# The sixteen tiles of the first MLP modulation block in the arena's eight places, at pieces 21 to 37 instead of 22 to 53

**Profile.** The page is one execution under the profiler, slowest core; times in us unless marked ns, Lnnn a source line. Parts: engine busy times, 40 slices in busy tenths (PEclk is TensorE's granted clock), DMA queues, the critical chain, the costliest instruction groups (busy, mean ns, idle before and its releaser), DMA issues.

```text
span 2398.6 us, 29297 instructions
## 1 busy us (share of the span) xinstructions
PE 2312.1 (96%) x11145; PEld 1904.2 (79%) x11145; DVE 1703.1 (71%) x2050; ACT 1133.2 (47%) x1576; POOL 19.2 (1%) x52
## 2 busy tenths in 40 slices
PE   3799999999999999999999999999999999999998
PEld 3687788878888888888878787887888888888887
DVE  7986788889877887887768667776675455455455
ACT  3253445455534434434446445465553443443453
POOL 1000000000000000000000000000000000000000
PEclk9699999999999999999999999999999999999999
DMA  9989977889988899989878897575787666666653
GB/s 366 384 270 365 356 262 229 295 278 370 332 299 296 295 319 318 319 316 301 302 233 279 286 343 250 158 253 179 249 270 220 184 188 189 192 186 193 188 188 124
DMA packets 321075, 637.08 MB, mean 266 GB/s; under 512 B 21068, under 2 KB 43048, under 8 KB 320552
## 3 DMA queue, kind: packets, MB, share of 16 engines
q1 hardware_dynamic: 314432, 625.49, 78.1%
q10 hardware_dynamic: 6504, 9.72, 1.2%
HBM read 633.00 MB, written 2.13 MB: 265 GB/s over the span
## 4 chain that ended last, share of the span: by engine, by line
PE 86%; DVE 7%; DMA 3%; issue 2%; ACT 1%; SPq 0%; POOL 0%; ACTq 0%; DVEq 0%; POOLq 0%
PE acc L1776 18%; PE acc L1778 18%; PE acc L1777 18%; PE pair L1776 7%; PE pair L1778 7%; PE pair L1777 7%; DVE ada_acc L1236 3%; PE bank_T L1638 2%; DVE w_lo L1306 1%; DMA arena<-in_ada_w 1%; PE acc L1800 1%; PE pair L1827 1%; PE bank_O L1638 1%; DMA cw_raw<-in_nsa_cmp_v_w 1%; PE pair L1835 1%
## 5 line engine op out<-in xcount | busy, mean ns | idle before, releaser
L1306 DVE TENSOR_TENSOR w_lo<-w_raw,w_hi 128x1024 fp32r<-128x1024 f32 (+3 forms) x764 | 905.8, 1190 | 385.9 <-ACT w_hi L799 384.9
L799 ACT ACTIVATE w_hi<-w_raw 128x1024 fp32r<-128x1024 f32 (+3 forms) x764 | 783.8, 1031 | 693.8 <-PE acc L1778 434.7
L1776 PE MATMUL acc<-w_hi,hT_hi 128*128 128x512 f32 (+3 forms) x1536 | 607.5, 396 | 15.7 <-DVE hT_lo L1421 8.2
L1778 PE MATMUL acc<-w_lo,hT_hi 128*128 128x512 f32 (+3 forms) x1536 | 589.1, 384 | 0.0
L1777 PE MATMUL acc<-w_hi,hT_lo 128*128 128x512 f32 (+3 forms) x1536 | 587.7, 383 | 0.0
L1236 DVE SCALAR_TENSOR_TENSOR ada_acc<-w_raw,silu_c,ada_acc 128x1024 f32<-128x1024 f32 x285 | 364.4, 1279 | 0.5 <-DVE small L1387 0.2
L1776 PEld LDWEIGHTS acc<-w_hi,hT_hi 128*128 128x128 f32 x1536 | 291.3, 190 | 85.2 <-issue 14.9
L1778 PEld LDWEIGHTS acc<-w_lo,hT_hi 128*128 128x128 f32 x1536 | 290.6, 189 | 56.0
L1777 PEld LDWEIGHTS acc<-w_hi,hT_lo 128*128 128x128 f32 x1536 | 291.9, 190 | 50.0 <-issue 0.5
L1776 PE MATMUL acc<-w_hi,uT_hi 128*128 128x512 f32 (+1 forms) x656 | 256.3, 391 | 0.0
L1778 PE MATMUL acc<-w_lo,uT_hi 128*128 128x512 f32 (+1 forms) x656 | 254.6, 388 | 0.0
(11 more groups left out here) (253 smaller groups left out, 1907.7 us busy)
## 6 DMA issues: line engine op xcount, KB each, us to landing
w_raw<-in_mlp_w SPq DMA_DIRECT2D x512, 512.0 KB, 4.7
w_raw<-in_ada_w SPq DMA_DIRECT2D x320, 512.0 KB, 5.7
w_raw<-in_w_in SPq DMA_DIRECT2D x112, 512.0 KB, 5.0
arena<-in_ada_w SPq DMA_DIRECT2D x64, 512.0 KB, 11.0
w_raw<-in_w_out SPq DMA_DIRECT2D x64, 512.0 KB, 5.5
cw_raw<-in_nsa_cmp_k_w SPq DMA_DIRECT2D x32, 512.0 KB, 6.7
cw_raw<-in_nsa_cmp_v_w SPq DMA_DIRECT2D x32, 512.0 KB, 7.0
w_raw<-in_w_in SPq DMA_DIRECT2D x16, 388.0 KB, 6.4
```

Source lines behind the costliest of these rows:

```text
L799: a.activation(w_hi[:, at % RING, :, 0:n], w_raw[:, i % RAW, :, 0:n], ACT.Copy).then_inc(hi_done, 1)
L1306: v.tensor_tensor(w_lo[:, at % RING, :, 0:n], w_raw[:, RING_NO["lo", Q] % RAW, :, 0:n], w_hi[:, at % RING, :, 0:n].bitcast(F32), ALU.subtr ...
L1776: pe.matmul(o, st_hi[:, kt + k, tok], wh, start=first and k == 0, stop=False)
L1778: mm = pe.matmul(o, st_hi[:, kt + k, tok], wl, start=False, stop=last and k == 1)
```

**Starting point.**

| | before |
|---|---|
| median of 3 runs (lowest to highest) | 2399.65 us (2398.88 to 2400.06) |
| profiled execution | 2400.43 us, its span 2398.6 us |
| busy share of TensorE, VectorE, ScalarE | 96%, 71%, 47% |
| mean granted clock of TensorE | 0.987 of full speed |
| read from memory | 633 MB, 265 GB/s over the span |

**Task.**

```
c_act = silu(c)
mod = c_act @ ada_w + ada_b                    # (1, 12288)
sh_a, sc_a, gt_a, sh_m, sc_m, gt_m = split(mod, 6)
h = rms_norm(x, norm_mix) * (1 + sc_a) + sh_a
cq, ckv, kr, ... = split(h @ w_in)             # three attention mixers in parallel
x = x + gt_a * (concat(normed mixers) @ w_out)
h = rms_norm(x, norm_mlp) * (1 + sc_m) + sh_m
x = x + gt_m * (square(relu(h @ mlp_w1)) @ mlp_w2)
```

**Patch.** All 16 tiles of block (0, "M", 0), numbers 64 to 79, are loaded into the arena's places instead of the ring `w_raw`, and `block_at` gets pieces 21 to 37 instead of 22 to 53. The places are given by a list, `FIRST_SLOT`: tiles 64 to 66 take places 5, 6 and 7, the next five 0 to 4, the next five 0 to 4 again, the last three 0 to 2. `FIRST_BEFORE` names the tile that had the place before, for whose use SP waits; `FIRST_USE` counts the uses of a place for the landing semaphore. In `LOADS` the new tiles are ranked no earlier than `lo` of piece 18.

```
-        block_at(0, "M", 0, 22, 53, "adaM0")
+        block_at(0, "M", 0, 21, 37, "adaM0")
...
-FIRST_TILES = 64
+FIRST_TILES = 80
+FIRST_SLOT = [n % FIRST_RING for n in range(64)] + [5, 6, 7] + list(range(5)) * 2 + [0, 1, 2]
+FIRST_USE = [FIRST_SLOT[:n].count(FIRST_SLOT[n]) for n in range(FIRST_TILES)]
+FIRST_BEFORE = [max([k for k in range(n) if FIRST_SLOT[k] == FIRST_SLOT[n]], default=None) for n in range(FIRST_TILES)]
...
-    LOADS.append((DVE_AT["ada", n - FIRST_RING] if n >= FIRST_RING else -1, DVE_AT["ada", n], "ada", n))
+    free = DVE_AT["ada", FIRST_BEFORE[n]] if n >= FIRST_RING else -1
+    if n >= 64:
+        free = max(free, DVE_AT["lo", 18])
+    LOADS.append((free, DVE_AT["ada", n], "ada", n))
...
                 if n < FIRST_TILES:
+                    slot = FIRST_SLOT[n]
                     if n >= FIRST_RING:
-                        sp.wait_ge(ada_used, n - FIRST_RING + 1)
-                    sp.dma_start(first_raw[:, n % FIRST_RING, :].rearrange("p (s d) -> p s d", s=2), src
-                                 ).then_inc(first_landed[n % FIRST_RING], 16)
+                        sp.wait_ge(ada_used, FIRST_BEFORE[n] + 1)
+                    sp.dma_start(first_raw[:, slot, :].rearrange("p (s d) -> p s d", s=2), src
+                                 ).then_inc(first_landed[slot], 16)
...
-                    raw = first_raw[:, n % FIRST_RING, :]
-                    dve.wait_ge(first_landed[n % FIRST_RING], 16 * (n // FIRST_RING + 1))
+                    raw = first_raw[:, FIRST_SLOT[n], :]
+                    dve.wait_ge(first_landed[FIRST_SLOT[n]], 16 * (FIRST_USE[n] + 1))
```

**Effect.** The kernel needs nearly the same time, 0.26% more.

| | before | after |
|---|---|---|
| median of 8 runs (lowest to highest) | 2400.38 us (2398.66 to 2402.44) | 2407.39 us (2404.59 to 2409.45) |
| ratio, 95% interval | | 1.0026 (1.0017 to 1.0036) |
| profiled execution, its span | 2400.43 us, 2398.6 us | 2406.99 us, 2405.2 us |
| mean granted clock | 0.987 | 0.990 |

The change costs 7 us; 6.47 were forecast. The page of the kernel after has the lines that answer to the earlier trace rows: GB/s in 40 slices, the chain by engine, the loads to the arena.

The account below looks back on a forecast made before the run. TensorE was taken as the bound (86% of the chain). 6.21 - 0.50 + 0.85 - 1.63 = +4.93 us, plus 1.54 for the clock, made +6.47: 2406.90, less 0.78, forecast 2406.1 us; range 2397.5 to 2410.

Parts of the forecast that it names:

- The moved loads: Eight loads fill the DMA hole at 134 us, six leave the full stretch after 167.82; costed at nothing.
- Rival C: Arena places 0 to 4 refill too late, VectorE stands 3 us more before `vcT`: 2409.1 us; chance 0.10.
- Tile work on VectorE: More tiles stand before `lo` of piece 25, 3.60 us instead of 1.86, making it and TensorE 1.74 us late.
- The wait that the change adds: At the end of piece 36, `adaM0a` waits for the `vcT` eviction on the same bank; piece 37 starts +6.21 us.
- The rest: `ks` wait after piece 37 goes (-0.50), `adaM0b` after piece 40 +0.85, old transpositions at pieces 52 and 53 -1.63 us.
- the old pair: Transpositions formerly at pieces 52 and 53, whose removal was to give -1.63 us.
- The clock: After the new wait TensorE falls to its lower level, 1.2 GHz, and loses 1.54 us.
- Rival A: Relieved DMA brings compression weights sooner, both long waits and their slow clock vanish: 2397.7 us; chance 0.20.
- Rival B: VectorE's other waits in pieces 22 to 38 absorb the extra 4.14 us, `vcT` out as before: 2402.2 us; chance 0.18.

Follow-up runs that it names:

- (2): Kernel before, steps at their old pieces, with only the load path changed: twelve of the sixteen tiles in arena places; 2400.50 us, 0.9999.
- (3): Kernel before with only the `block_at` line changed to pieces 21 to 37, all sixteen loads staying in ring `w_raw`; 2408.17 us, 1.0029.
- Experiment 6: Kernel after without the multiply-adds of the four tiles after pieces 25, 28, 31 and 34, their loads kept; 2403.70 us, 1.0016.
- Experiments 1: Kernel after with transpositions `adaM0a` and `adaM0b` back at pieces 50 and 53; 2405.63 us, 1.0020, and in a second set 2402.83 us, 1.0009.
- 5: Kernel after with `adaM0a` and `adaM0b` on the other bank of transpositions, at their early pieces; 2403.49 us, 1.0013.
- Experiment 4: Kernel before without the block's sixteen loads, VectorE reading an array already in SBUF instead; 2400.86 us, 1.0005.
- (7): Kernel before with the compression weights' loads one step earlier in SP's order (`CW1_LEAD` 2 instead of 3); 2394.31 us, 0.9974.

**Why the prediction was right, and where not.**

In the traces of before and after the same product can be followed. Start in the kernel after less start in the kernel before, us:

```
piece     19     25     28     37   late in 37    38     41     54
       +0.32  +2.06  +3.25  +6.29     +7.79    +7.09  +8.30  +6.64
```

*The moved loads.* Costed at nothing, and right: 0.9999 without the rest (2). That the rest without them has 1.0029 (3) proves less, since there a cost of the ring stands in for the clock's. The 389 GB/s that the prediction calls a ceiling is none in its own rows (399 at 238 us); no term hangs on it. Rival C (tiles land late) falls too: VectorE waits for no tile between 139 and 190 us.

*Tile work on VectorE.* `lo` of piece 25 was forecast late by 1.74 us; 2.06 - 0.32 = 1.74. What the prediction did not have is that the crowding reaches TensorE a second time, through ScalarE: 3.25 - 2.06 = 1.19, one tile (1.20). It traced the new bank wait only at `adaM0a`, not at the ordinary transposition after piece 27. Experiment 6 shows this step: without one of the tiles ahead, it is gone. For the total of the kernel after this hardly matters, since the later wait takes it in, as the prediction said it would ("or less where TensorE loses more on the way").

*The wait that the change adds.* `vcT` out at 187.04 (forecast 187.10), piece 37 at 187.59 (187.51). That close an agreement is in part luck, since 0.32 us of it were lost before piece 19, outside the change. The wait itself is 2.28 us instead of 4.1: TensorE was already 3.27 us late when it got there, not 1.74, and the row counts from the modelled end of the matmul before. Experiments 1, 5 and 3 show that this turn on the bank, and not the loads, holds most of the time: 3.9 us come back with the late turn, 4.9 on another bank, and the wait is there (2.6) when the order is changed alone. Rival B, VectorE not late at `vcT`, is refuted by the eviction's end.

*The rest.* `ks` no longer waits (7.79 to 7.09: -0.70, forecast -0.50); `adaM0b` costs +1.21, above the upper bound of 1.04 (0.54 of wait, and its transposes); the old pair gives 6.64 - 8.30 = -1.66 (forecast -1.63).

*The clock.* 7.79 - 6.29 = 1.50 us (forecast 1.54). The Trainium skill, "TensorE: Matmul & The Clock Gate", section "What's actually happening", says that the throttled clock is the default and activity releases it; the trace agrees here, with a granted clock of 0.87 in 180 to 190 us and 0.96 in the next ten. But that this term came true was in part luck. The prediction gave as its reason that the new wait is no shorter than the old 2.60 and 2.76 us; it was shorter (2.28), and the clock fell all the same. At the same place it fell behind 2.29 us in the kernel after with `CW1_LEAD` 2 (granted clock 0.50 in 187 to 189 us, 1.07 us lost) and did not fall behind 2.58 us in experiment 3. The length of the wait alone does not decide it; what does was not found.

Sum at piece 54: +6.64 us against +6.47 forecast, or +6.32 if the 0.32 from before piece 19 is taken off; without the fall of the clock it would be some 5. The medians differ by 7.0.

*Rival A, the relief arrives.* It does appear, and is not used: 125 GB/s in 190 to 200 us, yet 7.5 us of waits for compression weights (6.1 before). Experiment 4 settles it: no loads, no gain. The Trainium skill, "Perfetto Trace Analysis", section "Optimization Strategy", advises to interleave stretches with different contended engines; the loads did fill the empty stretch here (385 GB/s at 134 us), and 0.9999 is what that gave. What shortens these waits is the loads' place in SP's order (7): in the kernel before, the late load leaves SP at 226.06 and its product starts at 236.73, and what the DMA engines did 40 us earlier does not reach it. This fits the prediction's reason, that the backlog is worked off at 218 us; the reason itself was not tested.

What stays open: after piece 54 the waits for compression weights shift by themselves. From piece 54 to 92 the kernel after gains 2.10 us on the profile of before, experiments 1 to 5 gain 0.7 to 2.4 and 6 loses 1.8; at the compression of layer 1 the kernel after loses 2.1 again. That these cancel here is luck. They may be why ratios of one kernel differ by 0.1%; that was not shown. A part is the clock: in the profile of before it falls behind both long waits, in that of the kernel after only behind the one at 250.92. What sets the rest was not found. How one step in SP's order becomes 7 us was not followed load by load either.

**What to carry to other kernels.**

When engines share a bank in a fixed order, the last link of a step moved forward is not its own work but whatever stands ahead of it on the bank: find which engine empties it, and what that engine does first. A hole in DMA traffic is worth filling only if a wait depends on the transfer that moves; leave those loads out once and see whether the wait goes. If it does not, move the load that is waited for in the issuing order: one number did that here, and paid 0.26%.

**What was not expected of the hardware.**

Whether TensorE's clock falls behind a wait did not follow from the length of the wait. In the kernel after, waits of 2.28 us (to 187.10) and 2.51 us (to 250.92) were followed by a stretch at half clock, the first of which cost 1.5 us more; waits of 2.45 us (to 243.31) and 2.29 us (to 291.28) were followed by a granted clock of 1.00 (243 to 247 and 291 to 295 us), and so was one of 2.58 us in experiment 3, longer than either of those behind which it fell here. The waits of 1.58 and 1.35 us were followed by 1.00 too (150 to 152 and 161 to 163 us). A cost like the 1.54 us of the prediction is thus better entered as one that may or may not come.
